# Sixteen elementwise operations moved from GpSimd to VectorE in a one-layer hybrid decoder

## The chip, the cores and the metric

The kernel runs on the 8 cores of one Trainium2 chip (trn2). Each core has TensorE (matmuls, results in PSUM), VectorE, ScalarE and GpSimd (elementwise work), and SP, which here only issues DMAs. The cores do not talk to each other: each computes its own 256 of the 2048 token rows. The metric is the device time of the slowest core, in microseconds.

## The reference

One layer works on x of 2048 tokens by 1024 channels, in float32, and has three sub-layers. Each takes `rmsnorm(x, g_pre)`, and adds `rmsnorm(result, g_post)` to x.

```
h = rmsnorm(x, g_mix_pre);  proj = h @ w_in
pool_out = pool_mixer(proj[..., :512])                # windows 2, 4, 8, 16, then 128x128 products
q, k     = silu(causal_conv(proj[..., 512:1536], 4 taps)); v, o_gate, gates from the other columns
hm       = mlstm_heads(q, k, v, gates)                # 4 heads, decayed matrix memory, whole prefix
x = x + rmsnorm(concat(pool_out, norm(hm) * sigmoid(o)) @ w_out, g_mix_post)
h = rmsnorm(x, g_xattn_pre);  mem_n = rmsnorm(mem, g_mem)       # 256 memory tokens
x = x + rmsnorm(softmax((h @ wq) (mem_n @ wk)^T / 16) (mem_n @ wv) @ wo, g_xattn_post)
h = rmsnorm(x, g_ffn_pre)
x = x + rmsnorm((silu(h @ w_gate) * (h @ w_up)) @ w_down, g_ffn_post)       # 2816 wide
```

## The kernel before

**Split products.** To multiply at float32 precision, every operand is held as a high half (rounded to the matmul's type) and a low half (the rest), and `three` (lines 444 to 448) issues three matmuls: high by high, high by low, low by high. So every weight panel of 128x1024 goes through three steps: SP loads it into one of four `raw` buffers, ScalarE copies it to the high half (`advance`, line 939; `w_out` with a scale, line 937), and another engine subtracts it from the loaded one to get the low half. That other engine is VectorE (lines 1263 and 1259), but for the six panels in `POOL_SPLIT`, which are GpSimd's (line 360). The panels form one list, `STREAM`; `post(p)` on an engine means: go on up to panel p of the part behind the prefix. SP loads panel n only when panel n - 4 has been split (line 327), in the order of the list.

**The stages.** Up to about 240 us the prefix is computed: values and keys of all 2048 positions of the window in four blocks of 512, with the memory state of the heads. Behind it, for the core's own 256 tokens (`TT` = 2 tiles of 128):

1. From about 241 us, the projections of the own tokens: four panels of queries (`own_panel(0)` to `(3)`, with `query` on VectorE: a product with the row scale and a four-tap convolution, lines 1449, 1385, 1387), four for pooling (`pool`, lines 1460 to 1472, `low_pool`, line 1477), four for the output gate (`out_gate`). `own_panel(p)` waits until VectorE has taken panel p - 2 out of its PSUM bank. Panels 2, 4, 5, 6, 7 and 9 are GpSimd's to split.
2. Scores and outputs of the heads (s_done, n_done), beside them the first four memory key panels (`memory_keys`, post 12 to 15) and w_out (post 16 to 23). The heads are normalised on VectorE (lines 1530 to 1545), turned by TensorE (`turn_gated`, line 731), split (lines 1115 and 1551), and multiplied by w_out (`share`).
3. `sub_layer(0)`: square sums on ScalarE, scaled rows and residual on VectorE. Its scaled rows need `both_gains[0]` (the product of g_mix_post and g_xattn_pre) and its next input needs `gained[0]`, x_own times g_xattn_pre. Beside it TensorE does the other key panels (post 24 to 27) and then the queries of the attention (post 28 to 35).
4. Attention: scores (xs_done), softmax on VectorE and ScalarE (lines 1650 to 1655, 1203), beside it the memory values (post 36 to 43), the turned probabilities (p_hi, p_lo), mem_v (lines 1219 and 1671), the product of the two (pv_done), wo (post 44 to 51), `sub_layer(1)`.
5. The feed-forward part, to the end, in which GpSimd does no arithmetic in either kernel.

**GpSimd's program** is a straight list (lines 355 to 400): load `inv_count`; six splits, with the four w_pool loads behind the second; wait for s_done and load two gain rows, spread over all partitions (line 368); wait for n_done and load x_own, 1 MB (line 371); `apply_gains(0)`, which is one product of two gain rows and two products of x_own with a gain (lines 382 and 384); `key_rest(0)` and `(1)`, the low halves of the keys (line 377); two gain loads; `key_rest(2)` and `(3)`; `apply_gains(1)` behind xs_done; the last gain load. Its DMAs go through a queue of their own (q0, software), SP's through q1.

**VectorE's program** is a straight list too: what stands behind a waiting instruction waits with it. In stage 2 it is post(14) to post(17), a wait for the square sums, post(18) and post(19), the heads, two key evictions (line 1521), post(20) and post(21), the low halves of the turned heads with post(22) and post(23) between.

Of the kernel before, what the change touches and what calls it, by code (L numbers as in the profile page):

```python
# [11 lines left out]
F32 = mybir.dt.float32  # L12
FR = mybir.dt.float32r
ACT = mybir.ActivationFunctionType
ALU = mybir.AluOpType
# [9 lines left out]
TT = OWN // P  # L25
EPS = 1e-6
N_MEM = 256
HEADS = 4
# [10 lines left out]
BLOCKS = SEQ // BLK  # L39
# [9 lines left out]
RAW = 4  # L49
UNIT = 1024  # L50
# [25 lines left out]
POST_AT = len(STREAM)  # L76
# [3 lines left out]
POOL_SPLIT = [POST_AT + p for p in (2, 4, 5, 6, 7, 9)]  # L80
# [53 lines left out]
def program(nc, t):  # L134
    with ExitStack() as es:
# [128 lines left out]
        pool_lo, key_lo, gains_ready, gained_ready = (sem(n) for n in ("pool_lo", "key_lo", "gains_ready", "gained_ready"))  # L264
# [41 lines left out]
        def split_done(n):  # L306

            if n < 2:
                return first_lo, n + 3
            if n in POOL_SPLIT:  # L310
                return pool_lo, POOL_SPLIT.index(n) + 1
            return lo_ready, n - 1 - sum(m < n for m in POOL_SPLIT)

# [26 lines left out]
        def _(g):  # L340
# [16 lines left out]
            for n, at in enumerate(POOL_SPLIT):  # L357
                g.wait_ge(hi_ready, at - 1)
                hi, lo = (slot(slot_of(at), low)[:, 0:UNIT] for low in range(2))
                nc.gpsimd.tensor_tensor(lo, raw[:, at % RAW, 0:UNIT], hi.bitcast(F32), ALU.subtract).then_inc(pool_lo, 1)  # L360
                if n == 1:

                    g.wait_ge(silu_done, HEADS * BLOCKS)
                    for to, grp in zip(w_pool, range(4)):
                        g.dma_start(to, t["w_pool"][:, grp]).then_inc(ld_inv, 16)
# [7 lines left out]
            def key_rest(pair):  # L373

                g.wait_ge(key_hi, pair + 1)
                hi, lo = (pair_of(mem_k, pair, low) for low in range(2))
                nc.gpsimd.tensor_tensor(lo, key_rows[pair % 2], hi.bitcast(F32), ALU.subtract).then_inc(key_lo, 1)

            def apply_gains(s):
                for gain_sem in ld_gain:  # L380
                    g.wait_ge(gain_sem, 16 * (s + 1))
                nc.gpsimd.tensor_tensor(both_gains[s], gain[:, 0], gain[:, 1], ALU.mult).then_inc(gains_ready, 1)
                for i in range(TT):
                    nc.gpsimd.tensor_tensor(gained[s][:, i], x_own[:, i], gain[:, 1], ALU.mult).then_inc(gained_ready, 1)

            g.wait_ge(ld_own, 16)
            apply_gains(0)
            key_rest(0)
            key_rest(1)
# [4 lines left out]
            key_rest(2)  # L394
            key_rest(3)

            g.wait_ge(xs_done, TT)
            apply_gains(1)
# [525 lines left out]
        def _(act):  # L924
# [242 lines left out]
            def sub_layer(s):  # L1167

                end = (MK_B, FF_U)[s]
                y_stats(s, 0, 0)  # L1170
                y_stats(s, 0, 1)
                y_stats(s, 1, 0)
                post(end + (1 if s else 3))
                split_rows(s, 0)
                y_stats(s, 1, 1)
                if s == 0:

                    post(end + 5)
                    x_stats(s, 0)
                    split_rows(s, 1)  # L1180
                    post(end + 7)
                    x_stats(s, 1)
                else:
                    x_stats(s, 0)
                    split_rows(s, 1)
                    post(end + 3)
                    x_stats(s, 1)

            sub_layer(0)
            post(31)  # L1190
            round_keys(2)
# [54 lines left out]
        def _(dve):  # L1246
# [3 lines left out]
            def advance(to):  # L1250

                for n in range(max(done[0], 2), to):
                    if n in POOL_SPLIT:
                        continue
                    data, (hi, lo) = parts(n)
                    if scaled(n):
                        for at, g in scaled(n):
                            dve.wait_ge(hi_ready, n - 1)
                            ins = nc.vector.scalar_tensor_tensor(lo[:, at], data[:, at], g,  # L1259
                                                                 hi[:, at].bitcast(F32), ALU.mult, ALU.subtract)  # L1260
                    else:
                        dve.wait_ge(hi_ready, n - 1)
                        ins = nc.vector.tensor_tensor(lo, data, hi.bitcast(F32), ALU.subtract)  # L1263
                    ins.then_inc(lo_ready, 1)
                    if STREAM[n] in SQUARED:
                        add_squares(n)
                done[0] = max(done[0], to)
# [256 lines left out]

            post(19)
# [23 lines left out]
            for i in range(TT):  # L1549
# [3 lines left out]
                post(22 + i)  # L1553

# [44 lines left out]
            def sub_layer(s):  # L1599
# [17 lines left out]
                if s == 0:  # L1617
# [4 lines left out]
                    post(end + 7)  # L1622
                scale_y(s, 1, 0, post_gain)
# [10 lines left out]
            dve.wait_ge(ld_own, 16)  # L1634
            sub_layer(0)
            memory_keys(3)
            post(35)
            dve.wait_ge(rx_out, 1)
# [13 lines left out]
            for i in range(TT):  # L1652
# [5 lines left out]
                post(41 + 2 * i)  # L1658
            for i in range(TT):
# [7 lines left out]
            for n in range(4):  # L1667
# [4 lines left out]
                                               mem_v(m, 0)[:, at].bitcast(F32), ALU.mult, ALU.subtract).then_inc(mv_lo, 1)  # L1672
            for q in range(HEADS):
# [87 lines left out]
```

## Time and profile before

| | |
|---|---|
| runs of the kernel | 675.25, 647.37, 660.16 us, median 660.16 |
| profiled execution, time | 646.11 us |
| its span, slowest core (core 5) | 644.1 us |
| spans of the 8 cores | 635.3 to 644.1 us |
| TensorE busy | 598.4 us, 93% |
| VectorE busy | 430.8 us, 67% |
| ScalarE busy | 295.1 us, 46% |
| GpSimd busy | 46.5 us, 7% |
| loaded from HBM | 80.04 MB |

Busy time is an average over stages. A TensorE that is busy may still run at half its clock: the granted clock is 1.00 at 2.4 GHz and 0.50 at 1.2 GHz. A record's length runs from its start to its end; an instruction that is held up while it runs shows a longer record and no wait. In the rows, PE is TensorE, DVE VectorE, ACT ScalarE and POOL GpSimd; "x3" is three instructions merged, and the time in brackets is the idle time before the first, with what ended it.

### The profile page before, as it was taken

To read this page: it belongs to the slowest core of one execution; us is meant where nothing else is said; L and a number is where in the kernel's file an instruction comes from. 1 tells how busy PE (TensorE), PEld (TensorE's weight loads), DVE (VectorE), ACT (ScalarE), POOL (GpSimd) and SP (SyncE) were. 2 spreads that over 40 slices of the span, in tenths; PEclk is the share of its full clock that TensorE was granted. 3 is DMA by queue.
4 is the path that set the end of the run, shared out by engine and by line. 5 is a ranking of instruction groups with operands and counts; after the bars stand their busy time and mean duration, and the time that the engine had idled before them with its cause. 6 is when DMAs were issued, how large, how long until landed. Compare 5 with 4: busy or idle time off the path is not lost.

```text
span 644.1 us, 9867 instructions; the slowest of 8 cores (635.3 to 644.1 us)
## 1 busy us (share of the span) xinstructions
PE 598.4 (93%) x3916; PEld 547.2 (85%) x3916; DVE 430.8 (67%) x699; ACT 295.1 (46%) x498; POOL 46.5 (7%) x40
## 2 busy tenths in 40 slices
PE   4999797999999998899989999797999999999996
PEld 3899795899899888879869998686999999999994
DVE  3839436754774489988689778648666655666655
ACT  4735434245145242237546535536544444444443
POOL 1000000000000004410260112000000000000000
PEclk9999897999999997999999999798899999999999
DMA  7823003012012103317746564522566566556521
GB/s 197 247 83 132 0 24 109 0 31 69 34 34 67 34 20 121 105 66 213 245 165 182 161 196 151 162 98 66 168 224 210 185 195 196 185 179 194 185 77 65
DMA packets 24588, 81.71 MB, mean 127 GB/s; under 512 B 2720, under 2 KB 4768, under 8 KB 24544
## 3 DMA queue, kind: packets, MB, share of 16 engines
q1 hardware_dynamic: 23136, 76.59, 38.0%
q0 software_dynamic: 1264, 4.46, 2.3%
q8 instruction: 31, 0.51, 0.3%
q14 instruction: 13, 0.11, 0.1%
q10 hardware_dynamic: 144, 0.05, 0.0%
HBM read 80.04 MB, written 1.05 MB: 126 GB/s over the span
## 4 chain that ended last, share of the span: by engine, by line
PE 62%; DVE 23%; DMA 6%; ACT 5%; issue 3%; SPq 0%; DVEq 0%; ACTq 0%
PE ps L446 16%; PE ps L447 16%; PE ps L448 16%; PE ps L457 6%; PE ps L458 5%; DVE conv L1387 4%; DVE v_slots L1263 2%; DMA raw<-in_w_k 2%; DVE w_slots L1263 2%; PE ps L530 1%; DVE w_slots L1259 1%; DVE conv L1385 1%; ACT w_slots L939 1%; DMA raw<-in_wo 1%; DMA raw<-in_w_out 1%
## 5 line engine op out<-in xcount | busy, mean ns | idle before, releaser
L1263 DVE TENSOR_TENSOR v_slots<-raw,v_slots 128x1024 fp32r<-128x1024 f32 (+1 forms) x57 | 68.4, 1227 | 25.1 <-ACT v_slots L939 25.0
L1263 DVE TENSOR_TENSOR w_slots<-raw,w_slots 128x1024 fp32r<-128x1024 f32 x54 | 64.8, 1222 | 29.4 <-ACT w_slots L939 29.1
L939 ACT ACTIVATE w_slots<-raw 128x1024 fp32r<-128x1024 f32 x58 | 59.4, 1048 | 15.2 <-DMA raw<-in_wo 7.3
L446 PE MATMUL ps<-turned,w_slots 128*128 128x256 f32 x216 | 62.5, 289 | 0.8 <-DVE turned L1595 0.8
L447 PE MATMUL ps<-turned,w_slots 128*128 128x256 f32 x216 | 62.3, 288 | 0.0
L448 PE MATMUL ps<-turned,w_slots 128*128 128x256 f32 x216 | 62.2, 288 | 0.0
L939 ACT ACTIVATE v_slots<-raw 128x1024 fp32r<-128x1024 f32 (+1 forms) x59 | 60.2, 1050 | 3.5 <-DMA raw<-in_w_v 3.5
L447 PE MATMUL ps<-turned,v_slots 128*128 128x256 f32 x200 | 56.0, 280 | 0.0
L448 PE MATMUL ps<-turned,v_slots 128*128 128x256 f32 x200 | 56.0, 280 | 0.0
L446 PE MATMUL ps<-turned,v_slots 128*128 128x256 f32 x200 | 55.9, 280 | 0.0
L457 PE MATMUL ps<-v_slots,late_slots 128*128 128x264 f32 x192 | 49.0, 295 | 4.6 <-ACT gates L992 4.6
L1387 DVE SCALAR_TENSOR_TENSOR conv<-u,columns,conv 128x512 f32<-128x512 f32 (+1 forms) x60 | 48.0, 801 | 2.1
L458 PE MATMUL ps<-v_slots,late_slots 128*128 128x256 f32 x192 | 48.2, 288 | 0.0
L446 PEld LDWEIGHTS ps<-turned,w_slots 128*128 128x128 f32 x216 | 42.6, 197 | 1.5 <-issue 1.1
L446 PE MATMUL ps<-late_slots,w_slots 128*128 128x512 f32 (+1 forms) x96 | 37.4, 389 | 7.0 <-DVE kn L1312 5.7
L447 PEld LDWEIGHTS ps<-turned,w_slots 128*128 128x128 f32 x216 | 42.6, 197 | 0.4
L448 PEld LDWEIGHTS ps<-turned,w_slots 128*128 128x128 f32 x216 | 42.6, 197 | 0.0
L457 PEld LDWEIGHTS ps<-v_slots,late_slots 128*128 128x128 f32 x192 | 37.7, 196 | 5.1 <-ACT gates L992 4.8
L1000 ACT ACTIVATE k_t<-conv 128x512 f32<-128x512 f32 x16 | 10.1, 631 | 65.5 <-DVE conv L1387 65.4
L447 PEld LDWEIGHTS ps<-turned,v_slots 128*128 128x128 f32 x200 | 37.6, 188 | 0.4
L446 PEld LDWEIGHTS ps<-turned,v_slots 128*128 128x128 f32 x200 | 37.5, 188 | 0.4
L448 PEld LDWEIGHTS ps<-turned,v_slots 128*128 128x128 f32 x200 | 37.9, 190 | 0.0
(324 smaller groups left out, 1615.0 us busy)
## 6 DMA issues: line engine op xcount, KB each, us to landing
raw<-in_w_gate SPq DMA_DIRECT2D x22, 512.0 KB, 3.3
raw<-in_w_up SPq DMA_DIRECT2D x22, 512.0 KB, 4.6
raw<-in_w_down SPq DMA_DIRECT2D x22, 512.0 KB, 3.8
raw<-in_x SPq DMA_DIRECT2D x15, 512.0 KB, 4.2
raw<-in_wk SPq DMA_DIRECT2D x8, 512.0 KB, 3.3
raw<-in_w_out SPq DMA_DIRECT2D x8, 512.0 KB, 6.6
raw<-in_wq SPq DMA_DIRECT2D x8, 512.0 KB, 5.3
raw<-in_wv SPq DMA_DIRECT2D x8, 512.0 KB, 5.7
```

The costliest lines, as they stand in the source:

```text
L446: nc.tensor.matmul(out, w[0], x[0], start=start, stop=False)
L447: nc.tensor.matmul(out, w[0], x[1], start=False, stop=False)
L448: return nc.tensor.matmul(out, w[1], x[0], start=False, stop=stop)
L457: nc.tensor.matmul(ps[:, bank, 0:VA], x[xl], w[wl][:, 0:VA], start=begin, stop=end)
L458: ins = nc.tensor.matmul(ps[:, bank + 1, 0:VW - VA], x[xl], w[wl][:, VA:VW], start=begin, stop=end)
L530: ins = nc.tensor.matmul(out, kn[:, i % 2, h], vn[:, v_slot(n), h], start=i == 0 and h % 2 == 0, stop=i == tiles - 1 and h % 2 == 1)
L939: ins = nc.scalar.activation(hi, data, ACT.Copy)
L1000: nc.scalar.activation(k_t[:, h], conv[:, n % 2], ACT.Silu).then_inc(silu_done, 1)
L1259: ins = nc.vector.scalar_tensor_tensor(lo[:, at], data[:, at], g, hi[:, at].bitcast(F32), ALU.mult, ALU.subtract)
L1263: ins = nc.vector.tensor_tensor(lo, data, hi.bitcast(F32), ALU.subtract)
L1385: own.after(nc.vector.tensor_scalar(to, tap(0), taps[:, panel, 0:1], None, ALU.mult))
L1387: ins = nc.vector.scalar_tensor_tensor(to, tap(c), taps[:, panel, c:c + 1], to, ALU.mult, ALU.add)
```

## The change

All sixteen arithmetic operations that GpSimd does behind the prefix become VectorE's: six splits, four `key_rest`, and two times one product of gains and two products with x_own. GpSimd keeps its DMAs, in the same order and behind the same signals. On VectorE each operation gets a place in the list: the splits in panel order; `join_gains(0)` (the gain product) behind the head weights and ahead of post(14) to (17); `gain_rows(0)` (the two products with x_own) behind post(17) and ahead of post(18), (19) and the heads, with the wait for x_own that stood in front of `sub_layer(0)`; `key_rest(0)` and `(1)` behind post(23); `key_rest(2)` behind post(31) inside `sub_layer(0)`; `key_rest(3)` behind post(35); `join_gains(1)` behind the softmax products; `gain_rows(1)` behind the low halves of mem_v. On ScalarE `round_keys(2)` moves from behind `sub_layer(0)` to ahead of its last `x_stats`.

```diff
 SQUARED = [u for u in STREAM if u[0] in ("x", "mem")]
-POOL_SPLIT = [POST_AT + p for p in (2, 4, 5, 6, 7, 9)]
 FF_AT = {u: FF_U + n for n, u in enumerate(ffn_order())}
...
-        pool_lo, key_lo, gains_ready, gained_ready = (sem(n) for n in ("pool_lo", "key_lo", "gains_ready", "gained_ready"))
+        key_lo, gains_ready, gained_ready = (sem(n) for n in ("key_lo", "gains_ready", "gained_ready"))
...
                 return first_lo, n + 3
-            if n in POOL_SPLIT:
-                return pool_lo, POOL_SPLIT.index(n) + 1
-            return lo_ready, n - 1 - sum(m < n for m in POOL_SPLIT)
+            return lo_ready, n - 1
...
             g.dma_start(spare[:, 3072:4096], t["inv_count"].partition_broadcast(P)).then_inc(ld_inv, 16)
-            for n, at in enumerate(POOL_SPLIT):
-                g.wait_ge(hi_ready, at - 1)
-                hi, lo = (slot(slot_of(at), low)[:, 0:UNIT] for low in range(2))
-                nc.gpsimd.tensor_tensor(lo, raw[:, at % RAW, 0:UNIT], hi.bitcast(F32), ALU.subtract).then_inc(pool_lo, 1)
-                if n == 1:
-                    g.wait_ge(silu_done, HEADS * BLOCKS)
-                    for to, grp in zip(w_pool, range(4)):
-                        g.dma_start(to, t["w_pool"][:, grp]).then_inc(ld_inv, 16)
+            g.wait_ge(silu_done, HEADS * BLOCKS)
+            for to, grp in zip(w_pool, range(4)):
+                g.dma_start(to, t["w_pool"][:, grp]).then_inc(ld_inv, 16)
             g.wait_ge(s_done, HEADS)
...
-            def key_rest(pair):
-                g.wait_ge(key_hi, pair + 1)
-                hi, lo = (pair_of(mem_k, pair, low) for low in range(2))
-                nc.gpsimd.tensor_tensor(lo, key_rows[pair % 2], hi.bitcast(F32), ALU.subtract).then_inc(key_lo, 1)
-            def apply_gains(s):
-                for gain_sem in ld_gain:
-                    g.wait_ge(gain_sem, 16 * (s + 1))
-                nc.gpsimd.tensor_tensor(both_gains[s], gain[:, 0], gain[:, 1], ALU.mult).then_inc(gains_ready, 1)
-                for i in range(TT):
-                    nc.gpsimd.tensor_tensor(gained[s][:, i], x_own[:, i], gain[:, 1], ALU.mult).then_inc(gained_ready, 1)
-            g.wait_ge(ld_own, 16)
-            apply_gains(0)
-            key_rest(0)
-            key_rest(1)
             g.wait_ge(gained_ready, TT)
...
             g.dma_start(gain[:, 0], t["g_xattn_post"].partition_broadcast(P)).then_inc(ld_gain[0], 16)
-            key_rest(2)
-            key_rest(3)
-            g.wait_ge(xs_done, TT)
-            apply_gains(1)
             g.wait_ge(x_ready, 4 * TT)
...
                     post(end + 7)
+                    round_keys(2)
                     x_stats(s, 1)
...
             sub_layer(0)
-            post(31)
-            round_keys(2)
             round_keys(3)
...
                 for n in range(max(done[0], 2), to):
-                    if n in POOL_SPLIT:
-                        continue
                     data, (hi, lo) = parts(n)
...
+            def key_rest(pair):
+                dve.wait_ge(key_hi, pair + 1)
+                hi, lo = (pair_of(mem_k, pair, low) for low in range(2))
+                nc.vector.tensor_tensor(lo, key_rows[pair % 2], hi.bitcast(F32), ALU.subtract).then_inc(key_lo, 1)
+            def join_gains(s):
+                for gain_sem in ld_gain:
+                    dve.wait_ge(gain_sem, 16 * (s + 1))
+                nc.vector.tensor_tensor(both_gains[s], gain[:, 0], gain[:, 1], ALU.mult).then_inc(gains_ready, 1)
+            def gain_rows(s):
+                if s:
+                    dve.wait_ge(x_ready, 2 * TT)
+                else:
+                    dve.wait_ge(ld_own, 16)
+                for i in range(TT):
+                    nc.vector.tensor_tensor(gained[s][:, i], x_own[:, i], gain[:, 1], ALU.mult).then_inc(gained_ready, 1)
+            join_gains(0)
+            post(17)
+            gain_rows(0)
             post(19)
...
                 post(22 + i)
+            key_rest(0)
+            key_rest(1)
...
                     post(end + 7)
+                    key_rest(2)
                 scale_y(s, 1, 0, post_gain)
...
-            dve.wait_ge(ld_own, 16)
             sub_layer(0)
...
             post(35)
+            key_rest(3)
             dve.wait_ge(rx_out, 1)
...
                 post(41 + 2 * i)
+            dve.wait_ge(xs_done, TT)
+            join_gains(1)
             for i in range(TT):
...
                                                mem_v(m, 0)[:, at].bitcast(F32), ALU.mult, ALU.subtract).then_inc(mv_lo, 1)
+            gain_rows(1)
             for q in range(HEADS):
```

## Rows read from the trace of the kernel before

**Rows 1.** Busy time per stretch: us, TensorE, its weight loads, VectorE, ScalarE, GpSimd, granted clock, DMA.

```profile
228.00:296.00 68.00, 62.33 (x363) 54.99 (x362) 61.66 (x108) 25.30 (x38) 17.22 (x10) 0.92 0.29 89
296.00:332.00 36.00, 32.92 (x216) 29.19 (x216) 27.67 (x36) 19.04 (x37) 15.12 (x8) 1.00 0.68 212
332.00:383.00 51.00, 50.52 (x392) 48.62 (x391) 40.29 (x62) 29.85 (x55) 3.86 (x5) 1.00 0.59 181
...
412.00:420.00 8.00, 7.70 (x48) 7.73 (x49) 2.73 (x5) 1.79 (x3) 0.00 (x0) 0.70 0.05 19
```

**Rows 2.** Timeline of GpSimd: start, length, engine, line, operation, result and sources.

```profile
241.32 2.63 POOL L360 TENSOR_TENSOR v_slots<-raw,v_slots 128x1024 fp32r<-128x1024 f32 x1 [53.49 <-ACT v_slots L939]
...
299.02 0.54 POOL L368 DMA_DIRECT2D k_t<-in_g_xattn_pre  x1
305.81 0.71 POOL L371 DMA_DIRECT2D vn<-in_x_own  x1 [6.25 <-PE ps L725]
...
383.82 2.39 POOL L382 TENSOR_TENSOR spare<-k_t 128x1024 f32<-128x1024 f32 x1 [19.52 <-PE ps L448]
```

**Rows 3.** Timeline of VectorE, 240 to 266.

```profile
240.94 4.34 DVE L1387 SCALAR_TENSOR_TENSOR conv<-u,columns,conv 128x512 f32<-128x512 f32 x3
...
247.85 2.33 DVE L1387 SCALAR_TENSOR_TENSOR conv<-u,columns,conv 128x512 f32<-128x512 f32 x3
...
250.21 1.23 DVE L1263 TENSOR_TENSOR v_slots<-raw,v_slots 128x1024 fp32r<-128x1024 f32 x1
...
252.20 3.64 DVE L1387 SCALAR_TENSOR_TENSOR conv<-u,columns,conv 128x256 f32<-128x256 f32 x3
...
264.57 1.53 DVE L1387 SCALAR_TENSOR_TENSOR conv<-u,columns,conv 128x256 f32<-128x256 f32 x3
```

**Rows 4.** Timeline of VectorE, 319 to 395.

```profile
319.57 5.91 DVE L1259 SCALAR_TENSOR_TENSOR w_slots<-raw,columns,w_slots 128x1024 fp32r<-128x1024 f32 x2
...
384.90 1.34 DVE L1651 TENSOR_SCALAR stats<-stats 128x4 f32<-128x4 f32 x1
...
388.71 3.31 DVE L1655 TENSOR_TENSOR vn<-vn,stats 128x1024 f32<-128x1024 f32 x1
...
394.42 1.22 DVE L1655 TENSOR_TENSOR rows<-rows,stats 128x1024 f32<-128x1024 f32 x1
```

**Rows 5.** Timeline of TensorE, the waits it had and the turn of the heads.

```profile
246.33 1.23 PE L553 MATMUL ps<-ident,m_rs 128*128 128x128 f32 x4 [2.17 <-DVE m_rs L123]
...
319.71 0.98 PE L731 MATMUL ps<-ident,kn 128*128 128x128 f32 x7
...
326.13 0.50 PE L446 MATMUL ps<-w_slots,turned 128*128 128x512 f32 x1 [2.54 <-DVE turned L1551]
...
412.30 0.55 PE L446 MATMUL ps<-late_slots 128*128 128x256 f32 x1 [4.80 <-DVE late_slots L1671]
```

**Rows 6.** DMA issues: result and source, queue, count, KB each, median us to landing.

```profile
vn<-in_x_own POOLq DMA_DIRECT2D x1, 1024.0 KB, 12.8
...
k_t<-in_g_xattn_pre POOLq DMA_DIRECT2D x1, 512.0 KB, 7.1
```

**Rows 7.** DMA queues in 305.8 to 309.8: packets, MB, share of 16 engines.

```profile
DMA packets 338, 1.25 MB, mean 311 GB/s; under 512 B 34, under 2 KB 34, under 8 KB 338
q1 hardware_dynamic: 337, 1.25, 101.4%
q0 software_dynamic: 1, 0.00, 0.0%
```

**Rows 8.** Timeline of VectorE and of ScalarE at the panels of w_out.

```profile
301.05 2.36 DVE L1263 TENSOR_TENSOR w_slots<-raw,w_slots 128x1024 fp32r<-128x1024 f32 x2 [1.87 <-ACT w_slots L939]
...
309.79 1.15 ACT L937 ACTIVATE v_slots<-raw,columns 128x1024 fp32r<-128x1024 f32 x1 [0.93 <-DMA raw<-in_w_out]
```

**Rows 9.** Stretches of core 3: us, TensorE busy, granted clock, DMA share, GB/s.

```profile
317.00:319.00 2.00, 0.00 (x0) 1.00 0.00 0
...
321.00:323.00 2.00, 2.00 (x9) 0.50 0.00 0
```

## The prediction

> **What bounds the kernel now.** I read the busy time per stretch first [rows 1]. TensorE is full from 332 to 383 us (50.5 of 51.0) and has holes in 228 to 296 and in 296 to 332; 412 to 420 ran at a granted clock of 0.70, behind a wait of 4.80 us [rows 5]. What GpSimd computes lies before 391, so the change pays or costs in these places or nowhere. In 228 to 296 VectorE is busy 61.7 of 68.0 us and sets the pace; TensorE's queue and VectorE's take turns bank by bank.
>
> Next the GpSimd records [rows 2]: six splits of a 128x1024 panel (the first stands there, 2.63 us), one product of gains per sub-layer (the second, 2.39 us) with two more products of 128x1024 behind it, and four `key_rest`.
>
> Then VectorE beside them [rows 3]. Three instructions of L1387 at 128x512 take 2.33 us at 247.85, and 4.34 us at 240.94, when GpSimd started a split at 241.32: 2.0 us lost. Three at 128x256 take 1.53 us, and 3.64 at 252.20, beside GpSimd's second split: 2.1 lost. All six splits have such a partner; two stand in the rows. The other stages show the same [rows 4]: two scaled splits take 5.91 us at 319.57, while two plain ones take 2.36 alone [rows 8]; the softmax product of 128x1024 takes 3.31 at 388.71 against 1.22 at 394.42; a 128x4 scalar operation takes 1.34 us at 384.90, just while GpSimd multiplies from 383.82; its own length I take as 0.2, an estimate from a width of 4, and the second of the two fares like it. So VectorE already stands still for about 2 us while GpSimd does a piece that VectorE itself does in 1.23, at 250.21 [rows 3]. GpSimd's work is not free cover now; that is the base of my sum.
>
> Last, TensorE's waits [rows 5]: 2.17 us for m_rs at 246.33, 2.54 for `turned` at 326.13, 4.80 for mem_v at 412.30, all released by VectorE behind such stretched records.
>
> **The change, part by part.** Shifts are against the profiled execution: span 644.1, time 646.1 us. A following instruction starts about 1.15 us behind a split of 128x1024, so I price each moved one at 1.15, and the four `key_rest` (half as wide) at 0.6 each: in all 12 x 1.15 + 4 x 0.6 = 16.2 us more on VectorE. What is taken off it: six times about 2.0; 5.91 - 2.4 = 3.5 and about 2 more in 319 to 332; 1.1 + 1.0 + 2.1 = 4.2 in 384 to 392; together 21.7.
>
> *228 to 296, the six splits.* All are ahead of TensorE's need in both kernels, and ScalarE's half is done before VectorE comes to them, so they add no wait. VectorE is the path: 6 x 2.0 removed, 6 x 1.15 added, **-5.1 us**, rounded **-5.2** as one of the six now covers a short wait for ScalarE. The gain of the first also lets TensorE's 2.17 us shrink. SP waits for splits in order, and each of these now comes no later than before. w_pool's four loads leave earlier, no longer behind a split.
>
> *296 to 332, the gains and x_own.* This is where the change adds waits. `join_gains(0)` stands ahead of post(14) to post(17) and waits for two gain loads, `gain_rows(0)` ahead of post(18), post(19) and the whole normalisation of the heads and waits for x_own. Queued behind: these splits, so the four `raw` buffers, so SP's next loads of w_out, so TensorE's shares. The gain loads leave 5.2 us earlier (the second at 293.8 instead of 299.02) [rows 2]; with the 7.1 us of [rows 6] it lands at 300.9, the product ends at 302.0, and post(14) starts there, 1 us later than before [rows 8]. VectorE has used up its 5.2 us; TensorE does not see it, as it meets post(14)'s panel only in `memory_keys(2)`, behind two panels and both outputs. x_own leaves at 300.6 instead of 305.81 [rows 2]. Its 12.8 us are not transfer: in 305.8 to 309.8 its queue moved a single packet while SP's queue moved 1.25 MB at 311 GB/s of w_out loads that had been issued before it [rows 7]. Now post(14) is split at about 303, so x_own goes ahead of these loads. Estimate: 1.5 us to start (between nothing and the 4 us of that row, nearer to nothing as the engines are free), then 1.05 MB at 311 GB/s = 3.4 us: lands at 305.5, within VectorE's post(16) and post(17). The bounds are 3.4 us, the bytes alone, and the row's own 12.8 (313.4). I take 5, since the loads that held it are now behind it. The two products end at 309.2. The w_out panels of post(18) and post(19) come next: 1.05 MB more, 3.4 us, so ScalarE starts post(19) at about 309.0 instead of 309.79 [rows 8]: **-0.8**. The 5.2 us have shrunk to 0.8, for ScalarE and VectorE are bound by transfers here and now load 1 MB more ahead of them.
>
> A rule bears on this: the Trainium skill, "DMA: Bandwidth & Descriptors", Arbitration, says that a DMA engine takes its queues in turn, packet by packet. The rows speak otherwise here (one packet in 4 us). By the rule x_own and the first w_out panel would share, x_own would land some 2 us later, and the stage would gain about 0.8 us less.
>
> From ScalarE's post(19) to the w_out splits at 319.57 [rows 4] it is 9.8 us of short steps, unchanged: 318.8. Then TensorE turns the heads, which it did at 319.71 with no wait [rows 5]. It now comes there at 314.5 and idles 4.3 us. The turned halves follow quickly, as post(20) and post(21) take 2.4 instead of 5.9. At full clock TensorE would be through its transposes and the 12 matmuls behind them 3.9 us later (326.13 - 2.54 - 319.71), at 322.7, 3.4 ahead of 326.13. But core 3, whose TensorE stood empty in this place, got a clock of 0.50 afterwards [rows 9], and behind the 4.80 us wait it was 0.70 on the mean of 8 us [rows 1], while the 2.54 us wait cost no clock (1.00 in that stretch) [rows 1]. 4.3 is nearest to 4.80, so I take a lower clock for some 5 us, which costs 2.5: -0.9, and I add -0.6, an estimate, since post(23)'s split is stretched no more and holds up the last shares less. **This stage ends at -1.5** (ends: -4 with full clock, +4 with the 12.8 us). The first-stage gain is given back here for the most part.
>
> *332 to 383.* TensorE is full. `key_rest(2)`, `key_rest(3)` cost VectorE 1.2 us, beside 51.0 - 40.3 = 10.7 us idle; ScalarE's `round_keys(2)` moves up. **0**; if that cover is gone, 1.2.
>
> *383 to 420.* The softmax chain on VectorE loses the first 1.1 and the 2.1 us, and part of the second 1.0; post(40) to post(43) come 3.7 us sooner, so the in_wo loads behind them, ScalarE's post(47), p_hi, mem_v. `join_gains(1)` falls into a wait for a split, `gain_rows(1)` into TensorE's 48 matmuls of probabilities by values. The 4.80 us wait falls to about 1.1: **-3.7**; with so short a wait the clock stays, and of 8.0 x 0.30 = 2.4 us I count 2.0: **-5.7** (ends -3 and -7.2).
>
> Behind 420 nothing is moved: 0. Sum: -1.5 - 5.7 = **-7.2 us**, 1.1%; the profiled execution would take 638.9. It is the fastest of the runs shown (647.4, 660.2, 675.3); from their median, 660.2 - 7.2 = **653.0**.
>
> **Rivals.** (a) *Nothing is given back* in 296 to 332: x_own lands in time and the clock stays; -5.2 less TensorE's 2.5 + 0.6 us waits, then -5.7 to -7.2: -14, 646.2. For: x_own no longer has the w_out loads ahead of it, and the 2.54 us wait cost no clock. Against: the transfers set post(19), and a wait of 4 us is new. Chance 0.14. (b) *x_own lands late*, as in its row. VectorE idles until 313.4, 2.3 us of products, splits until 318, heads at 325.5: TensorE is up to +4, and with -5.7 the sum is -3 to 0: 657 to 660. Chance 0.17, since the row shows 12.8 and the reason for a shorter time is an inference from one stretch. (c) *Slower: the long records are not GpSimd's doing.* If VectorE keeps them (say, since it meets DMA traffic), the 16.2 us stand on the path with nothing taken off: 676. It decides at 16.2 of the 21.7 us: if less comes off, VectorE's path is longer than before; if less than 3 comes off, by over 2%. Against it: each long record begins or is open when a GpSimd record starts, and none is found between them. Chance 0.05. (d) Like (b) but with the 383 to 420 gain held by the in_wo transfers: within 2 us of 660, chance 0.10. My forecast, -4 to -12: 0.54.
>
> **The numbers.** The gains reach from -14 to +2, so 646 to 662 from the median; an execution of the same kernel differs by 28 us between the runs shown, and the median of the new one may fall nearer to its fastest (647.4 - 7.2 = 640). Range 637 to 662. Two per cent is 13.2 us, what a measurement here can tell from none: faster 0.16 (a, and half of the forecast's far edge), slower 0.06 (c, and the end of b), same 0.78.
>
> **What would show it.** VectorE's L1387 and L1385 with no record over 0.8 us; the softmax product at 1.2; GpSimd with DMA issues alone; x_own 5 to 6 us after its issue; an idle TensorE of some 4 us ahead of L731 and a clock under 1 after it; the 4.80 us wait near 1. I am wrong if x_own takes over 8 us, if the wait at L731 is over 6, or if the wait for mem_v stays at 4.

## The result and the profile after

The changed kernel took 655.15 us in the median of its runs (654.08 to 655.38), the kernel before 653.91 us (647.37 to 675.25). The ratio is 1.0111, 95% interval 1.0067 to 1.0154: slower by about 1%, where the sum of the prediction says 638.9 / 646.1 = 0.989. The ratio leaves out executions that stand over 1.5% above the fastest of the same kernel: none of the changed kernel, and the two longest of the four of the kernel before, so it compares about 655 with 647.5 us. What lies behind the 655 is seen in the spans of the profiled execution (654.08 us), with the mean granted clock of each core:

```profile
core 0: 651.7 us, clock 0.932
core 1: 651.1 us, clock 0.932
core 2: 633.4 us, clock 0.976
core 3: 637.0 us, clock 0.974
core 4: 636.2 us, clock 0.976
core 5: 630.3 us, clock 0.978
core 6: 652.1 us, clock 0.934
core 7: 649.7 us, clock 0.933
```

Cores 2 to 5 took 634.2 us on the mean, 5.9 less than the same cores before (640.2). Cores 0, 1, 6 and 7 took 651.2, with less clock. All five executions of the changed kernel, the profiled one included, had at least four such cores. Busy time per stretch of core 5 (the columns are those of [rows 1]):

```profile
228.00:296.00 68.00, 64.05 (x420) 57.04 (x418) 57.46 (x115) 33.30 (x46) 3.24 (x6) 1.00 0.38 120
296.00:332.00 36.00, 30.57 (x165) 26.51 (x165) 28.14 (x46) 15.42 (x40) 1.26 (x2) 0.91 0.57 191
332.00:383.00 51.00, 51.00 (x397) 49.33 (x396) 43.15 (x63) 30.56 (x60) 0.53 (x1) 1.00 0.53 176
...
412.00:420.00 8.00, 8.00 (x36) 6.49 (x35) 1.68 (x3) 2.08 (x7) 0.00 (x0) 1.00 0.49 163
```

Against [rows 1], VectorE is busy 4.2 us less in the first stretch although it does six more splits there, and TensorE's clock of 0.70 in the last is 1.00. In 296 to 332 there are 165 matmuls instead of 216, at a clock of 0.91. The count alone is no loss, as 228 to 296 now has 57 more (585 against 579 in both together); the lower clock and the new wait below are. The timeline of VectorE, core 5, at the places of [rows 3] and [rows 4]:

```profile
237.37 2.33 DVE L1353 SCALAR_TENSOR_TENSOR conv<-u,columns,conv 128x512 f32<-128x512 f32 x3
...
240.59 1.22 DVE L1229 TENSOR_TENSOR v_slots<-raw,v_slots 128x1024 fp32r<-128x1024 f32 x1
...
247.72 1.53 DVE L1353 SCALAR_TENSOR_TENSOR conv<-u,columns,conv 128x256 f32<-128x256 f32 x3
...
295.75 1.23 DVE L1501 TENSOR_TENSOR late<-k_t 128x1024 f32<-128x1024 f32 x1 [5.86 <-DMA k_t<-in_g_xattn_pre]
...
302.30 2.36 DVE L1510 TENSOR_TENSOR late<-vn,k_t 128x1024 f32<-128x1024 f32 x2 [0.66 <-DMA vn<-in_x_own]
...
315.71 2.47 DVE L1225 SCALAR_TENSOR_TENSOR w_slots<-raw,columns,w_slots 128x1024 fp32r<-128x1024 f32 x2
...
377.74 0.17 DVE L1644 TENSOR_SCALAR stats<-stats 128x4 f32<-128x4 f32 x1
...
383.84 1.23 DVE L1648 TENSOR_TENSOR rows<-rows,stats 128x1024 f32<-128x1024 f32 x1
```

Three of L1353 (L1387 before) take 2.33 and 1.53 us where they took 4.34 and 3.64; the two scaled splits 2.47 instead of 5.91; the scalar operation 0.17 instead of 1.34; the softmax product 1.23 instead of 3.31. New are the idle 5.86 us ahead of the gain product and 0.66 ahead of the rows, with splits of w_out queued behind both. The issues, with the median us to landing, of core 5 in 286 to 310:

```profile
vn<-in_x_own POOLq DMA_DIRECT2D x1, 1024.0 KB, 5.8
k_t<-in_g_mix_post POOLq DMA_DIRECT2D x1, 512.0 KB, 5.3
k_t<-in_g_xattn_pre POOLq DMA_DIRECT2D x1, 512.0 KB, 6.0
```

And what TensorE waited for on core 5 in 228 to 420 (line, us in total, times, longest):

```profile
PE ps L700 <- DVE rows L1487: 5.4, 1, 5.4
...
PE ps L415 <- DVE late_slots L1666: 0.3, 1, 0.3
PE ps L522 <- DVE m_rs L122: 0.2, 1, 0.2
```

The waits for mem_v (4.80, [rows 5]) and m_rs (2.17) are down to 0.3 and 0.2 us, and one of 5.4 us stands at the turn of the heads, L700 (L731 before). On core 0 this is what follows it (stretch, us, busy us of TensorE with its matmuls, of its weight loads, VectorE, ScalarE and GpSimd, granted clock, DMA):

```profile
318.00:322.00 4.00, 3.59 (x13) 3.21 (x14) 4.00 (x5) 2.44 (x4) 0.00 (x0) 0.50 0.30 88
324.00:328.00 4.00, 4.00 (x19) 3.32 (x18) 1.53 (x3) 0.00 (x0) 0.00 (x0) 1.00 0.90 257
330.00:340.00 10.00, 10.00 (x44) 8.44 (x43) 8.90 (x15) 7.68 (x16) 0.00 (x0) 0.81 0.01 2
340.00:480.00 140.00, 136.15 (x794) 125.32 (x793) 97.54 (x142) 71.17 (x131) 1.06 (x2) 0.80 0.49 151
480.00:500.00 20.00, 20.00 (x136) 18.78 (x135) 11.99 (x19) 8.73 (x12) 0.00 (x0) 0.92 0.57 189
```

0.50 was forecast for some 5 us; on core 0 it lasts 6.8 us, of which TensorE works about 5.5. Then the clock returns, and a level that the prediction has no term for begins: 0.81 for about 160 us, broken by one stretch of 0.50 near 450. In 340 to 480 core 0 does 794 matmuls; core 2, which waited 5.72 us at the same place, keeps its clock and does 899:

```profile
317.61 1.97 PE L700 MATMUL ps<-ident,kn 128*128 128x128 f32 x8 [5.72 <-DVE rows L1487]
340.00:480.00 140.00, 135.96 (x899) 124.72 (x898) 106.48 (x156) 76.86 (x136) 1.06 (x2) 0.98 0.53 171
```

So there are two questions: what the change itself does (cores 2 to 5), and what brings the 0.81. Below, an execution is called "low" when some cores had a mean clock under 0.95. It always was pairs of cores (0 and 1, 2 and 3, ...), four fifths of the cores at 0.93 to 0.94 as above, nearly all others at 0.81 to 0.92. That the 0.93 is the level of 0.81 for 160 us is seen in the five low executions that were profiled; of the others only the means are known.

### The profile page after: what moved, and what is told of

Its sections match the earlier page's. It is cut to its first block, busy times and chain, and to the rows that moved or that the text cites. A ratio compares the mean times of both kernels' runs of the same rounds, so it can differ in the third digit from the quotient of the medians.

```text
span 652.1 us, 9867 instructions; the slowest of 8 cores (630.3 to 652.1 us)
## 1 busy us (share of the span) xinstructions
PE 609.0 (93%) x3916; PEld 557.5 (85%) x3916; DVE 425.7 (65%) x715; ACT 296.2 (45%) x498; POOL 8.1 (1%) x24
## 4 chain that ended last, share of the span: by engine, by line
PE 78%; DVE 13%; DMA 4%; ACT 2%; issue 2%; SPq 0%; DVEq 0%; POOL 0%; ACTq 0%
PE ps L415 21%; PE ps L416 20%; PE ps L417 20%; PE ps L426 5%; PE ps L427 5%; DVE conv L1353 3%; DMA raw<-in_w_k 1%; PE ps L499 1%; DMA k_t<-in_g_xattn_pre 1%; DMA raw<-in_w_out 1%; DVE v_slots L1229 1%; DVE square_space L1242 1%; DVE u L1364 1%; DVE w_slots L1229 1%; DVE conv L1351 1%
## 5 line engine op out<-in xcount | busy, mean ns | idle before, releaser
L1229 DVE TENSOR_TENSOR v_slots<-raw,v_slots 128x1024 fp32r<-128x1024 f32 (+1 forms) x59 | 70.6, 1222 | 24.9 <-ACT v_slots L908 24.8
L1229 DVE TENSOR_TENSOR w_slots<-raw,w_slots 128x1024 fp32r<-128x1024 f32 x58 | 69.6, 1222 | 24.1 <-ACT w_slots L908 23.9
L415 PE MATMUL ps<-turned,w_slots 128*128 128x256 f32 x216 | 63.4, 294 | 0.7 <-DVE turned L1587 0.7
L416 PE MATMUL ps<-turned,w_slots 128*128 128x256 f32 x216 | 63.2, 292 | 0.0
L417 PE MATMUL ps<-turned,w_slots 128*128 128x256 f32 x216 | 63.2, 292 | 0.0
L417 PE MATMUL ps<-turned,v_slots 128*128 128x256 f32 x200 | 57.2, 286 | 0.0
L416 PE MATMUL ps<-turned,v_slots 128*128 128x256 f32 x200 | 57.2, 286 | 0.0
L415 PE MATMUL ps<-turned,v_slots 128*128 128x256 f32 x200 | 57.1, 286 | 0.0
L415 PEld LDWEIGHTS ps<-turned,w_slots 128*128 128x128 f32 x216 | 44.1, 204 | 1.4 <-issue 1.0
L416 PEld LDWEIGHTS ps<-turned,w_slots 128*128 128x128 f32 x216 | 44.1, 204 | 0.4
L417 PEld LDWEIGHTS ps<-turned,w_slots 128*128 128x128 f32 x216 | 44.0, 204 | 0.0
L1353 DVE SCALAR_TENSOR_TENSOR conv<-u,columns,conv 128x512 f32<-128x512 f32 (+1 forms) x60 | 41.9, 698 | 2.1
L416 PEld LDWEIGHTS ps<-turned,v_slots 128*128 128x128 f32 x200 | 39.1, 196 | 0.4
L415 PEld LDWEIGHTS ps<-turned,v_slots 128*128 128x128 f32 x200 | 39.1, 195 | 0.4
L417 PEld LDWEIGHTS ps<-turned,v_slots 128*128 128x128 f32 x200 | 39.4, 197 | 0.0
L969 ACT ACTIVATE k_t<-conv 128x512 f32<-128x512 f32 x16 | 10.1, 632 | 63.2 <-DVE conv L1353 63.2
```

What stands on the lines that cost most here:

```text
L415: nc.tensor.matmul(out, w[0], x[0], start=start, stop=False)
L416: nc.tensor.matmul(out, w[0], x[1], start=False, stop=False)
L417: return nc.tensor.matmul(out, w[1], x[0], start=False, stop=stop)
L969: nc.scalar.activation(k_t[:, h], conv[:, n % 2], ACT.Silu).then_inc(silu_done, 1)
L1353: ins = nc.vector.scalar_tensor_tensor(to, tap(c), taps[:, panel, c:c + 1], to, ALU.mult, ALU.add)
```

## The experiments

**First set, chip A: which part does what.** Theory W: the two new waits of VectorE leave TensorE idle over 5 us ahead of the heads, and this brings 0.50 and then 0.81. Rival T: the 0.81 has nothing to do with this stretch.

`e1_gains_late`: the changed kernel with both joins behind `key_rest(1)`.

```diff
-            join_gains(0)
-            post(17)
-            gain_rows(0)
             post(19)
...
             key_rest(1)
+            join_gains(0)
+            gain_rows(0)
```

> The changed kernel, with join_gains(0) and gain_rows(0) moved from ahead of post(14) to post(19) to behind key_rest(1), so that no wait for a gain load or for x_own stands ahead of the heads. Theory W (the wait): the new idle stretch of TensorE ahead of the turned heads (5.0 to 5.7 us on every core at about 310 to 318 us) is what comes before the granted clock of 0.81 on half of the cores; without it no core shows 0.81, all mean clocks are about 0.975, and the time is 636 to 640 us. Theory D (density): 0.81 comes since more work of several engines runs at once behind 296 us; it stays, and the time is 652 to 656. Theory C (chance, the state of this chip): 0.81 comes in some executions of every kernel, the changed one included.

Measured: 631.1 us, ratio 0.9755 (0.9716 to 0.9794), low in 1 of 5 executions; TensorE's wait ahead of the heads 0 to 2.6 us by core, the longest on core 5:

```profile
314.44 1.09 PE L700 MATMUL ps<-ident,kn 128*128 128x128 f32 x8 [2.57 <-DVE rows L1487]
```

It is faster than both kernels.

`e2_before_waits`: the kernel before, GpSimd's arithmetic untouched, with the two waits alone on VectorE.

```diff
+            for gain_sem in ld_gain:
+                dve.wait_ge(gain_sem, 16)
+            post(17)
+            dve.wait_ge(ld_own, 16)
             post(19)
```

> The kernel before, all arithmetic still on GpSimd, with only the two waits put into VectorE's list: for the two gain loads ahead of post(14) to (17), for x_own ahead of post(18) and (19). W: TensorE gets its idle stretch of 5 us or more ahead of the turn on every core, and 0.81 appears on four or more cores in every execution: 655 to 665 us. D: no core shows 0.81, the time is that of the kernel before plus what the waits cost, 648 to 653. C: 0.81 in some executions only.

Measured: 653.8 us, ratio 1.0095 (1.0057 to 1.0132), low in 3 of 7. Waits of 3.9 to 8.4 us ahead of the heads and a clock of 0.50 around them, but no 0.81 in the profiled execution. The waits alone cost 5.4 us, medians of the executions at full clock (653.2 against 647.9).

`e3_filled`: the changed kernel, its order untouched, with TensorE busy in the idle stretch (nobody reads the result).

```diff
             pe.wait_ge(o_out, TT)
+            for _ in range(20):
+                nc.tensor.matmul(ps[:, Y_BANK[0][0]], slot(MEM_SLOT, 0)[:, 0:P], slot(MEM_SLOT, 0)[:, 0:BANK],
+                                 start=True, stop=True)
```

> The changed kernel with all its waits, and 20 additional matmuls of 128x512 (results overwritten, never used) ahead of TensorE's first shares of w_out, 4.6 us of work. They take up the idle stretch ahead of the turn but for about 1 us, and leave the rest as it is. W: neither the clock of 0.50 nor 0.81 follows, 634 to 640 us. D: more work still, so 0.81 stays or grows: 652 to 658.

Measured: 638.8 us, ratio 0.9867 (0.9825 to 0.991), low in 1 of 5; 0.6 to 3.6 us of the wait are left, and 0.50 stands at this place on one core only.

`e4_splits_only`: the kernel before with `POOL_SPLIT = []`, so only the six splits move.

> The kernel before with only the six panel splits moved to VectorE; gains and key_rest stay with GpSimd. W: no wait is added ahead of the heads, so no 0.81; the 5.2 us of the first stage are kept, less up to 2 that the transfers take back: 642 to 645 us, 0.7% faster than before. D: 0.81 on part of the cores in part of the executions.

Measured: 644.1 and 644.8 us at full clock, 3.4 under the kernel before beside it (647.9); the two low ones 653.3 and 655.0. Its trace (an execution at full clock) spoke against theory W in its plain form already. Cores 2 and 4 have the longest idle stretches of all, 11.3 and 9.8 us, with no new wait on VectorE, and 0.50 for 10 us there, but 1.00 behind it. Core 2:

```profile
322.83 1.97 PE L729 MATMUL ps<-ident,kn 128*128 128x128 f32 x8 [11.31 <-DVE rows L1519]
330.00:340.00 10.00, 10.00 (x45) 8.23 (x44) 5.36 (x11) 5.24 (x13) 1.69 (x2) 1.00 0.41 132
```

The times and counts of this set fitted theory W, so the second set looked for the cause in the stretch.

**Second set, chip B: the stretch by itself.** The changed kernel again (`after_again`); `e5_gap` (e1, with five products of 128x1024, which nobody reads, ahead of the heads on VectorE); `e6_join_late` and `e7_rows_late`, each with one of the two joins late.

```diff
             post(19)
+            for _ in range(5):
+                own.after(nc.vector.tensor_tensor(both_gains[0], spare[:, 2048:3072], spare[:, 2048:3072], ALU.mult))
```

> The changed kernel once more, beside the others of this call. If the clock of 0.81 belongs to the kernel (W, and D as well), every execution has it on at least two cores and the fast comparison stays at 1.01 (654 to 656 us). If it was the state of the chip during the first measurement (C), most executions are free of it, and the time is 636 to 640 us, a ratio of 0.985.

> gains_late with five additional products of 128x1024 on VectorE (results overwritten) ahead of the heads, 5.8 us. They make TensorE wait 5 us or more ahead of the turned heads, with no wait for a transfer and no gain work there. W: the idle stretch alone is enough; the clock goes to 0.50 on all cores, and 0.81 comes in nearly every execution: 650 us and more. If the idle stretch is not enough, 635 to 640 us, 5 to 8 above gains_late, and 0.81 in no more executions than in gains_late (1 of 5).

> The changed kernel with only join_gains(0) moved behind key_rest(1) (GpSimd's load of g_ffn_pre waits for it too); gain_rows(0) with its wait for x_own stays ahead of post(18). post(14) to (17) no longer wait for the gain loads, so SP's w_out loads leave some 6 us sooner, ahead of x_own. If the wait for the gain loads makes TensorE's idle stretch, it shrinks to under 3 us unless x_own now lands late (over 8 us behind its issue) and makes one of its own; W: 0.81 follows the idle stretch. 632 to 640 us if it is gone.

> The changed kernel with only gain_rows(0) moved behind key_rest(1); join_gains(0) with its wait for the gain loads stays ahead of post(14). The w_out loads still leave late, behind x_own, so the idle stretch of TensorE should stay at 4 to 5 us (gain_rows(0) itself was over before the transfers): W: 0.81 in most executions, 652 to 656 us.

Measured: the changed kernel 655.0 us, low in 7 of 8 executions (the free one took 638.7); e5 654.3 us, ratio 1.0146 (1.0093 to 1.0199), low in 7 of 7; e6 656.5 and e7 655.6 us, low in 6 of 6 each, with waits of 3.8 to 5.7 us ahead of the heads: either wait of VectorE alone makes the idle stretch. In e6 the w_out loads leave ahead of x_own again, and x_own lands late again, on core 0:

```profile
vn<-in_x_own POOLq DMA_DIRECT2D x1, 1024.0 KB, 10.0
308.68 2.36 DVE L1511 TENSOR_TENSOR late<-vn,k_t 128x1024 f32<-128x1024 f32 x2 [10.06 <-DMA vn<-in_x_own]
```

The counts looked like proof of theory W. But the kernel before, in whose profile one core of eight has such a stretch (core 3, 6.22 us, and no 0.81 behind it), was low in 6 of 11 executions here, against 2 of 9 on chip A: stretch and chip were mixed up.

**Third set, chip C: shorter and elsewhere.** `e8_short_gap` is e5 with two products instead of five, `e9_gap_late` is e1 with six products ahead of mem_v's low halves, `e10_gains_only` the kernel before with only the gain work moved (so with the two waits), `e11_late_again` e1 once more.

> gains_late with two additional products of 128x1024 on VectorE ahead of the heads instead of five, 2.3 us: an idle stretch of 2 to 4.5 us, by core. W with a share by length: the clock goes to 0.50 on part of the cores, and 0.81 comes in part of the executions, more than in gains_late and fewer than with five products (7 of 7); 633 to 636 us in those free of it.

> gains_late with six additional products of 128x1024 on VectorE ahead of the low halves of mem_v, 6.9 us, so that TensorE idles 6 us or more at about 400 us instead of at 312. If any common idle stretch brings 0.81 (W in general), it comes in nearly every execution, now from about 410 us on: 648 to 655 us. If it belongs to the place ahead of the turned heads, the time is 637 to 641, and 0.81 is as rare as in gains_late.

> The kernel before with only the gain work (join_gains and gain_rows of both sub-layers, six operations) moved to VectorE at the changed kernel's places; splits and key_rest stay on GpSimd. W: the waits make the idle stretch of 5 us, so 0.81 in nearly every execution, and the first stage gains nothing: 657 to 662 us. If it needs the denser first stage too, 642 to 648 and 0.81 in no more than half of the executions.

> gains_late once more (join_gains(0) and gain_rows(0) behind key_rest(1)), beside the others of this call, for a firm rate. The idle stretch ahead of the turned heads was 0 to 2.6 us there. W: 0.81 in at most 2 of some 8 executions, the kernel before in its usual share of them (8 of 20 so far in the two calls), the changed one in nearly all (12 of 13); time 630 to 633 us, ratio 0.975.

Measured: e8 635.7 us, ratio 0.982 (0.9779 to 0.986), low in 0 of 4; e9 643.0, ratio 0.9931 (0.9904 to 0.9958), in 1 of 10; e10 644.1, ratio 0.9945 (0.9916 to 0.9974), in 3 of 10; e11 632.5, ratio 0.9767 (0.9721 to 0.9812), in 1 of 6; the kernel before 648.0, low in 7 of 24. The waits that did not bring it, for e9 on core 0 and for e10 on core 0:

```profile
PE ps L415 <- DVE late_slots L1667: 7.7, 1, 7.7
```

```profile
324.03 1.97 PE L720 MATMUL ps<-ident,kn 128*128 128x128 f32 x8 [5.72 <-DVE rows L1510]
```

e10 has the idle stretch of the changed kernel, as long and at the same place, on all 8 cores, and kept its clock in 7 of 10 executions. Theory W in its plain form was in doubt; what was missing was the changed kernel beside the others on one chip.

**Fourth and fifth set, chip D, both.** `f1_after` and `g1_after` are the changed kernel, `f2_gains_late` and `g2_gains_late` are e1, `f3_filled` is e3, `f4_gains_only` is e10.

> The changed kernel, unaltered, beside three kernels whose idle stretch of TensorE ahead of the turned heads is shorter or stands in a kernel less changed. If the granted clock of 0.81 comes from the long idle stretch whatever the chip: 0.81 on at least one pair of cores in most executions, 650 to 656 us. If it is the chip that decides, and this one is like the chip on which the kernel before kept its clock in 16 of 24 executions: 0.81 in a minority of executions, and a time near 639 to 641, 1.2 per cent under the kernel before.

> The changed kernel with join_gains(0) and gain_rows(0) behind key_rest(1), on the same chip as the changed kernel. Idle stretch decides: 0.81 in at most one execution in four, 631 to 634 us. Chip decides: 0.81 as often as in the changed kernel beside it, and the two differ by no more than the 5 us or so of the shorter wait.

> The changed kernel with 20 matmuls of 128x512 whose result nobody reads ahead of the first shares of w_out, on the same chip as the changed kernel: the rest of the order is unaltered, only the idle stretch is shorter. Idle stretch decides: 0.81 in at most one execution in four, 637 to 642 us. Chip decides: 0.81 as often as in the changed kernel beside it.

> The kernel before with only the gain work moved to VectorE (the six splits stay on GpSimd): the same idle stretch of 5.5 us on all cores as the changed kernel. Idle stretch alone decides: 0.81 as often as in the changed kernel beside it. Idle stretch with the splits on VectorE, so with TensorE less interrupted behind it, decides: seldom 0.81 here, 640 to 645 us, and often in the changed kernel.

> The changed kernel, unaltered, once more. On a chip where the kernel before keeps its clock in most executions: 638.5 to 640.5 us and a ratio near 0.988, as in f1. On a chip where the kernel before shows 0.81 in about half of its executions: 0.81 in nearly all executions of the changed kernel and a ratio between 1.00 and 1.015, as on the first two occasions.

> The changed kernel with join_gains(0) and gain_rows(0) behind key_rest(1), beside the changed kernel. On a chip where 0.81 is seldom: 631 to 634 us, ratio 0.976. On one where it is frequent: if the idle stretch ahead of the turned heads makes 0.81 likelier there, fewer executions with it than g1 has, and a ratio near 0.98; if it only depends on the chip, as many as g1 has, and 645 to 650 us.

| kernel | time, us | ratio, 95% interval | low |
|---|---|---|---|
| f1, changed | 639.9 | 0.988 (0.984 to 0.9921) | 1 of 6 |
| f2, joins late | 633.1 | 0.9763 (0.9709 to 0.9816) | 3 of 7 |
| f3, filled | 638.9 | 0.9864 (0.9827 to 0.990) | 1 of 7 |
| f4, gains only | 654.9 | 0.9939 (0.9897 to 0.9981) | 7 of 12 |
| before, beside them | 649.4 | | 10 of 17 |
| g1, changed | 639.2 | 0.9854 (0.9787 to 0.992) | 1 of 6 |
| g2, joins late | 639.7 | 0.9782 (0.9684 to 0.9879) | 3 of 6 |
| before, beside them | 650.6 | | 5 of 10 |

The unaltered changed kernel is faster here, by 1.1% if only executions at full clock are compared. Core 0 in f1, at the same places as above:

```profile
319.58 1.97 PE L700 MATMUL ps<-ident,kn 128*128 128x128 f32 x8 [5.72 <-DVE rows L1487]
318.00:322.00 4.00, 2.42 (x10) 2.33 (x11) 4.00 (x6) 1.27 (x2) 0.00 (x0) 0.50 0.02 5
324.00:328.00 4.00, 4.00 (x18) 3.24 (x17) 2.70 (x4) 0.92 (x2) 0.00 (x0) 0.95 0.92 220
330.00:340.00 10.00, 10.00 (x50) 8.29 (x49) 8.18 (x15) 7.84 (x16) 0.00 (x0) 1.00 0.02 6
340.00:480.00 140.00, 135.18 (x905) 124.09 (x904) 106.24 (x155) 76.86 (x139) 1.06 (x2) 0.99 0.61 170
```

The wait is 5.6 to 5.7 us on all 8 cores, longer than the 5.04 that stood ahead of the 0.81 on core 0 in the first profile; the clock goes to 0.50, comes back to 1.00, and no 0.81 follows (0.99 in 340 to 480). The long idle stretch is thus not enough for the 0.81, and theory W has fallen as it was stated. It is not needed either, as far as the counts go: on this chip the kernel with the shorter wait (f2 and g2, 6 of 13) was low more often than the one with the long one (2 of 12), and the kernel before in 15 of 27.

**What stays open.** On chip B, 26 of 27 executions of the four kernels with a long stretch were low, and 6 of 11 of the kernel before. The stretch may thus still make it likelier on some chips; e1 was never measured on chip B, and chip D could not tell. Every trace that caught the 0.81 (14 cores, in the first profile, `after_again`, `e5_gap`, `e6_join_late` and `e7_rows_late`) shows it beginning 1 to 7 us after the return from the 0.50 at the heads. On the two cores of a pair it begins within 0.2 us, each counted from its own start, also where their 0.50 ended 4.6 us apart (`after_again`). But these five profiles are all of kernels with the stretch, and where it begins in the kernel before no profile shows, so the place is told and the cause is not.

## Why the prediction was wrong, and where it was right

**At full clock.** Medians of the executions in which every core kept its clock:

| | before | changed | difference |
|---|---|---|---|
| chip B | 644.5 | 638.7 (one) | -5.8 |
| chip D, fourth set | 646.6 | 639.5 | -7.1 |
| chip D, fifth set | 645.9 | 639.0 | -6.9 |

The sum said -7.2, from 646.1 to 638.9. That the total agrees is in part luck: it was worked out on core 5, the slowest of the profiled execution, and on the mean of the eight cores f1 is 5.3 us shorter than the profile before (634.7 against 639.9). Where these 5.3 us come from differs from the sum too, as follows.

**GpSimd's cover is not free: right.** Each stretched record of [rows 3, 4] fell to the length of its plain fellow. Added up over all of VectorE's records behind 228 us, the excess over the plain fellows is about 16 to 21 us on the eight cores before (19 on core 5, where the sum has 21.7), and none is left in the changed kernel and in e1. e4 is 3.4 us faster by the splits alone, and e1, in which the two joins stand where their loads have long landed, 15 to 17 us (631.0 against 647.9, 632.4 against 647.4, 631.5 against 646.6), more than twice the changed kernel's gain. The Trainium skill, "SBUF — State Buffer", section "SBUF: two separate sides", says that VectorE with two SBUF inputs and GpSimd lock each other out of one shared pair of ports for a whole instruction; the 2.0 us that VectorE lost beside a piece of 2.4 to 2.6 us agree. The 128x4 operation with one tensor input, 1.34 against 0.17 us, was held up too.

**228 to 296, -5.2: right.** x_own was issued at 302.1 on the mean of the cores before and at 297.5 after, -4.6. On core 5 it is 305.81 to 296.52, but 3.6 of these 9.3 us were there before the first moved split (the group at 240.94 in [rows 3] starts at 237.37).

**x_own in 5 us instead of 12.8: right, and so is the reason.** 5.8 us on core 5, and 5.1 to 7.5 on the cores of the first profile. In e1 and e6, where w_out loads leave ahead of it again, it takes 10.1 to 12.7 and 9.4 to 10.6 us; in e7, where they stay behind it, 5.2 to 7.2. Rival (b) is out.

**296 to 332, -1.5: mis-sized.** ScalarE's post(19) was to come 0.8 us earlier. The row it was read from, 309.79 on core 5 [rows 8], was the latest of the eight. ScalarE on core 0 in the kernel before:

```profile
305.44 1.15 ACT L937 ACTIVATE v_slots<-raw,columns 128x1024 fp32r<-128x1024 f32 x1 [2.14 <-DMA raw<-in_w_out]
```

and on core 0 in f1:

```profile
309.67 1.15 ACT L906 ACTIVATE v_slots<-raw,columns 128x1024 fp32r<-128x1024 f32 x1 [0.74 <-DMA raw<-in_w_out]
```

On the mean of the cores it went from 306.4 to 309.1, 2.7 later, since the loads of post(18) and post(19) now stand behind two waits that they used to overtake. The turn of the heads went from 317.8 to 319.0 instead of 0.9 earlier, and TensorE idled 5.6 to 5.7 us ahead of it (4.1 to 5.7 in the first profile), not 4.3. So at this point all 4.6 us were given back and 1.2 more; the turn of the softmax products, 75 us on, stands at 394.5 against 394.4 (on cores 2 to 5 of the first profile at 394.0 against 395.0). The sum had 1.5 us left of the first two stages; 0 to 1 us was left. e2 shows the price of the waits alone, +5.4 us, and e1 against f1 that of having them in the changed kernel, 8 us (631.5 against 639.5 at full clock).

**The low clock, 2.5 us: the step that failed.** The 0.50 is there, on all cores of the first profile, for 6.8 us (3.4 on core 7), and its price was about right: 5.5 us of work in it on core 0 make some 2.8 us. What the sum has no term for is that part of the cores then run at 0.81 until about 490: 651.2 against 634.2 us, 17 us, more than all that the change gains. This made the change come out slower by 1.1%, where the sum forecast 1.1% faster. The prediction had the signs before it, an unexplained spread of 647 to 675 us, and used it only to widen its range; it took 660.2 less 7.2 as if the change moved every execution alike. In the first comparison all executions of the changed kernel were low: the ratio compares 655 with 647.5, and not 639 with 647.5. Why the 0.81 came there in all of them (the chip of that comparison is not on record), and on chip D in 2 of 12, stays open. That 653.0 lies near 655.15 is no merit of the working: the kernel's own effect was covered up by the clock.

**332 to 383, 0: right**, 51.00 of 51.00 us. **383 to 420, -5.7: right, and nearly all of the gain.** The wait of 4.80 us is 0.3 and the clock 1.00: 4.5 + 2.4 = 6.9 on core 5, near the far end. On the mean of the cores the product behind mem_v starts 3.3 us earlier in f1 (405.3 against 408.7), and the rest of the 5.3 us comes behind it, where 0.50 stood for 3.4 to 6.8 us before and no longer stands. e9 shows the reverse: a wait of 6.6 to 8.9 us at this place makes e1 slower by 10 us (642.7 against 632.4).

**What I named as telling me wrong** did not happen: on core 5 x_own took 5.8 us, the wait at the heads 5.4, mem_v's 0.3. None of the three watched the clock beyond the next few us.

## What to carry to other kernels

Moving elementwise work from GpSimd to VectorE pays when it removes stretched records; what it costs here is the waits that come with it, so give each moved instruction a place where what it waits for has long landed (e1: 2.4% faster than before, where the changed kernel has 1.1% at full clock). Read a row that carries a term of the sum on all cores, not on the slowest alone. And where the times of one kernel spread by 4%, count how often each kernel is in which clock, on more than one chip, before a 1% ratio is laid to the edit.

## What the hardware showed

There is a granted clock of 0.81 between 0.50 and 1.00. It takes pairs of cores (one to four pairs), began 1 to 7 us after a return from 0.50 where a trace caught it, lasted some 160 us, ended while TensorE was 20.00 of 20.00 us busy, and cost 17 us in the first profile. How often executions were low differed between chips: of the changed kernel 7 of 8 on chip B and 2 of 12 on chip D, of the kernel before 7 of 24 on chip C and 15 of 27 on chip D, which by itself may be chance. The price differed too: in the kernel before, cores with a mean clock of 0.93 to 0.94 were 17.6 us longer than those at 0.96 and over on chip B (means over its executions), and 7.4 and 8.2 us on chip D; in the changed kernel 18.1 on chip B and 12.3 in f1. So it does not go by the chip alone.
